# One decoder layer on one core: longer weight rows for the experts, cache rows turned by unit-matrix products, and four shifts of work between stages

### Which function is being tuned?

```
h = rmsnorm(x) with adaLN scale and shift
z = h @ w_in + b_in                 # feeds two mixers and two gates
A = mLSTM(z)                        # 4 heads x 128, matrix memory
B = sparse_attention(z, cache)      # 8 query heads x 64 in 2 key groups:
                                    #   compressed blocks, top-k blocks, window
m = sigmoid(ga) * (A @ up_a) + sigmoid(gb) * (B @ up_b)
x = x + gate1 * (m @ w_out)
h2 = rmsnorm(x) with adaLN scale and shift
p = top 4 of softmax(h2 @ w_router + b_router), 32 experts
y = x + gate2 * sum over the four: p_e * ((silu_clamped(h2 @ w_gate_e) * clamp(h2 @ w_up_e)) @ w_dn_e)
```

### Which lines change?

The names are those of the kernel above.

- `load_chunk`: a `w_gu` load is 256 whole rows, and in all loads a partition takes neighbouring rows, 16 KB in one run. TensorE goes through `w_gu` by four quarters (chunks), each waited for and given back by itself. So that the rows of the token block fit, `turn` in the loop picks columns of its input in steps of 2 or 4.
- The arithmetic for overflow blocks moves into three functions that VectorE calls behind blocks 0 to 4, which are written out ahead of its loop.
- The split of the biases moves behind the merge, to between the residual pieces.
- Three of the six last additions move from GpSimd to VectorE.
- In the rounds' `turn`, eight products of 64 x 128 cache columns by the unit matrix fill a bank; VectorE and ScalarE empty it in two copies of 128 x 256. The product for the mean goes to `bank_s`; ScalarE takes the square root from PSUM with EPS as bias; two activations on one number (`near`) stand ahead of and behind it.
- GpSimd counts up `stage_left` ahead of fetching round 0's rows and waits for the others afterwards, without a drain.

```diff
+def left_early(eng, who):
...
+    eng.nop().then_inc(sem("stage_left"), 1)
+def joined(eng, who):
+    eng.wait_ge(sem("stage_left"), 5 * barriers[who])
...
-    def turn(bank, rows):
+    def turn(bank, rows, per):
         for j in range(4):
-            last = tr(ebank(bank)[:, j * P:(j + 1) * P], rows[:, j * P:(j + 1) * P])
+            c = j // per * per * P + j % per
+            last = tr(ebank(bank)[:, j * P:(j + 1) * P], rows[:, c:c + (P - 1) * per + 1:per])
         return last
...
-        for rh in range(2):
-            for q in range(2):
-                pe.wait_ge(sem(f"expert_weights_{2 * rh + q}"), 16 * e + 16)
-            for t in range(4):
+        for k in range(4):
+            pe.wait_ge(sem(f"expert_weights_{k}"), 16 * e + 16)
+            w = W[k].rearrange("p (t n) -> p t n", t=2)
+            for t in range(2):
                 for q in range(2):
-                    w = W[2 * rh + q].rearrange("p (t n) -> p t n", t=4)
                     for c in range(2):
-                        last = mm(beside(q, c), xT[:, 4 * rh + t, :], w[:, t, c * 512:(c + 1) * 512], False, rh == 1 and t == 3)
+                        last = mm(beside(q, c), xT[:, 2 * k + t, :], w[:, t, q * D + c * 512:q * D + (c + 1) * 512], False, k == 3 and t == 1)
             last.then_inc(sem("gu_filled"), 1)
...
-        turn(6, ub).then_inc(sem("act_turning"), 1)
+        turn(6, ub, 4).then_inc(sem("act_turning"), 1)
         pe.wait_ge(sem("rows_copied"), e + 2)
-        turn(7, xr).then_inc(sem("rows_turning"), 1)
+        turn(7, xr, 2).then_inc(sem("rows_turning"), 1)
...
-        if m == 4:
-            ve.wait_ge(sem("bias_loaded"), 48)
-        if m in (4, 5, 6):
-            k = m - 4
-            copy(bparts[0:96, k, :], brow[0:96, :], "bias_parts" if k == 2 else None)
-            if k < 2:
-                tt(brow[0:96, :], brow[0:96, :], bparts[0:96, k, :], sub)
+    def bias_part(k):
+        copy(bparts[0:96, k, :], brow[0:96, :], "bias_parts" if k == 2 else None)
+        if k < 2:
+            tt(brow[0:96, :], brow[0:96, :], bparts[0:96, k, :], sub)
...
+    ve.wait_ge(sem("bias_loaded"), 48)
+    bias_part(0)
     residual(2, 0)
     residual(2, 1)
+    bias_part(1)
+    bias_part(2)
+    rows2(0)
+    residual(0, 0)
     for t_ in (yb, GT, ohx):
         v(ve.memset(t_, 0.0))
     copy(ohx[0:96, 0:NEXP], K("expert_row", 96))
-    rows2(0)
-    residual(0, 0)
     residual(0, 1)
...
-    ts(ov, cnt, float(CAP), ALU.is_gt)
...
+    def over_blocks():
+        ts(ov, cnt, float(CAP), ALU.is_gt)
...
+    def over_experts():
...
+    def over_rows(i):
...
     def ve_block(e):
-        ve.wait_ge(sem("gu_filled"), 2 * e + 2)
+        ve.wait_ge(sem("gu_filled"), 4 * e + 4)
...
-    blocks(ve, ve_block)
+    ve_block(0)
+    over_blocks()
+    ve_block(1)
+    over_experts()
+    for i in range(3):
+        ve_block(2 + i)
+        over_rows(i)
+    blocks(ve, ve_block, 5)
     barrier(ve, "ve")
     for i, (o, n) in enumerate(TILES):
         ve.wait_ge(sem("tail_filled"), i + 1)
         for half in range(2):
             hs = slice(half * 512, half * 512 + 512)
             tt(fin[0:n, i, hs], ebank(2 * i + half)[0:n, :], gate2[0:n, i // 2, hs], mul, "y_gated")
+        for half in range(2):
+            if 2 * i + half > 2:
+                hs = slice(half * 512, half * 512 + 512)
+                tt(fin[0:n, i, hs], fin[0:n, i, hs], x[0:n, i, hs], add, "y_rows_late")
...
     def load_chunk(k, e):
-        r0 = (k // 2 if k < 4 else k - 4) * 512
         if k < 4:
-            src = wg[bass.ds(e, 1), r0:r0 + 512, (k % 2) * D:(k % 2 + 1) * D]
+            src = wg[bass.ds(e, 1), k * 256:(k + 1) * 256, :]
         else:
-            src = wd[bass.ds(e, 1), r0:r0 + 512, :]
-        dst = eslots[k].rearrange("p (t n) -> p t n", t=4)
-        sp.dma_start(dst, src.rearrange("o (t p) n -> p (o t) n", p=P)).then_inc(sem(f"expert_weights_{k}"), 16)
+            src = wd[bass.ds(e, 1), (k - 4) * 512:(k - 3) * 512, :]
+        sp.dma_start(eslots[k], src.rearrange("o (p t) n -> p (o t n)", p=P)).then_inc(sem(f"expert_weights_{k}"), 16)
...
-                sp.wait_ge(sem("gu_filled"), 2 * e1 - 1 + k // 2)
+                sp.wait_ge(sem("gu_filled"), 4 * e1 - 3 + k)
...
             for kind, ring in ((0, "v"), (1, "s")):
                 b = fill(pe, ring, ("cT", r, kind, m2))
-                for q in range(4):
-                    m, par = 2 * m2 + q % 2, q // 2
-                    last = tr(b[:, q * P:(q + 1) * P], tv[m][:, par, kind * P:(kind + 1) * P])
+                for g in range(2):
+                    for q in range(2):
+                        for par in range(2):
+                            c = kind * P + g * DH
+                            last = mm(b[par * DH:(par + 1) * DH, (2 * g + q) * P:(2 * g + q + 1) * P],
+                                      tv[2 * m2 + q][:, par, c:c + DH], ident, True, True)
                 filled(ring, last)
...
-        b = fill(pe, "v", ("kc_mean", r))
-        filled("v", mm(b[:, 0:P], K("half_mean"), t2[:, :], True, True))
+        b = fill(pe, "s", ("kc_mean", r))
+        filled("s", mm(b[:, 0:P], K("half_mean"), t2[:, :], True, True))
...
             for g in range(2):
-                for par in range(2):
-                    copy(cTs[0][par * DH:(par + 1) * DH, g, m2 * 32:(m2 + 1) * 32, :],
-                         b[g * DH:(g + 1) * DH, par * 256:(par + 1) * 256].rearrange("p (s u) -> p s u", u=8),
-                         VD if (g, par) == (1, 1) else None)
+                copy(cTs[0][:, g, :, m2 * 32:(m2 + 1) * 32], b[:, g * 256:(g + 1) * 256].rearrange("p (s u) -> p u s", u=8),
+                     VD if g else None)
...
-        b = got(("kc_mean", r))
-        ts(t2, b[:, 0:P], EPS, add, name=VD)
-        v(ve.nop(), "kc_var")
+        pass

     def norm_rows(r):
         kf = kc2.rearrange("p a b -> p (a b)")
-        ve.wait_ge(sem("kc_root"), 2 + r)
+        after(ve, "s", ("kc_mean", r))
...
             for g in range(2):
-                for par in range(2):
-                    act(cTs[1][par * DH:(par + 1) * DH, g, m2 * 32:(m2 + 1) * 32, :],
-                        b[g * DH:(g + 1) * DH, par * 256:(par + 1) * 256].rearrange("p (s u) -> p s u", u=8),
-                        ACT.Copy, SD if (g, par) == (1, 1) else None)
+                act(cTs[1][:, g, :, m2 * 32:(m2 + 1) * 32], b[:, g * 256:(g + 1) * 256].rearrange("p (s u) -> p u s", u=8),
+                    ACT.Copy, SD if g else None)
...
     def window(r):
+        act(near[0:1, 0:1], K("one", 1), ACT.Sqrt)
...
-        se.wait_ge(sem("kc_var"), 2 + r)
-        act(t2, t2, ACT.Sqrt, "kc_root")
+        b = got(("kc_mean", r))
+        act(t2, b[:, 0:P], ACT.Sqrt, SD, bias=K("eps"))
+        act(near[0:1, 1:2], K("one", 1), ACT.Exp)
...
+    left_early(pool, "pool")
     pool.wait_ge(sem("cache_index"), 1)
...
     window_rows(0)
-    barrier(pool, "pool")
+    joined(pool, "pool")
```

More of the change, by code:

```diff
@@ L403, in program @@
         cTk = (cT, zr[:, 0:2, 0:1024])
-        cTs = [c.rearrange("p g (u s) -> p g s u", u=8) for c in cTk]
+        cTs = [c.rearrange("p g (u s) -> p g u s", u=8) for c in cTk]
         PTw = zr[:, 2, 0:640].rearrange("p (t n) -> p t n", t=5)
@@ L407, in program @@
         st4 = take(16)
+        near = take(2)
         qTr = take(2, 32)
@@ L737, in rounds, with blocks @@
                     between(r)
-        def blocks(eng, body):
-            with eng.Fori(0, NEXP) as e:
+        def blocks(eng, body, first=0):
+            with eng.Fori(first, NEXP) as e:
                 body(e)
@@ L863, in ve_late @@
             v(gated_rows(0), "gated_ready")
-            ts(ov, cnt, float(CAP), ALU.is_gt)
-            for j in range(2, ROUNDS_OVER + 1):
-                ts(ovs, cnt, float(CAP * j), ALU.is_gt)
-                tt(ov, ov, ovs, add)
-            v(ve.memset(ovs, 0.0))
-            v(ve.tensor_tensor_scan(ove, ov, ovs, 0.0, add, add))
-            tt(ovs, ove, ov, sub)
             o3 = lambda t_: t_.rearrange("p (b e) -> p b e", b=OVER)
             full = [P, OVER, NEXP]
-            ids = K("over_id").unsqueeze(2).to_broadcast(full)
@@ L875, in ve_late @@
-            tt(o3(tmp32), ovs.unsqueeze(1).to_broadcast(full), ids, ALU.is_le)
-            tt(o3(tmp32b), ove.unsqueeze(1).to_broadcast(full), ids, ALU.is_gt)
-            tt(o3(tmp32), o3(tmp32), o3(tmp32b), mul)
-            tt(o3(tmp32b), o3(tmp32), K("expert").unsqueeze(1).to_broadcast(full), mul)
-            red(bfi, o3(tmp32b), add)
-            copy(over_e, bfi)
-            copy(over_n[:, 0:1], ove[:, NEXP - 1:NEXP], "over_known")
-            ts(ohx[0:96, NEXP:NBLK], bfi[0:96, :], K("expert_mod", 96), ALU.is_equal)
@@ L883, in ve_late @@
-            tt(o3(tmp32b), o3(tmp32), ovs.unsqueeze(1).to_broadcast(full), mul)
-            red(rnd64, o3(tmp32b), add)
-            tt(rnd64, K("over_id"), rnd64, sub)
-            ts(rnd64, rnd64, float(CAP), mul, float(CAP), add)
```

(32 more changed lines are left out.)

3 lines of the change are left out of this document (added).

### Where does the old version spend its time?

One profiled execution on the slowest core, in us unless ns is written; L12 is line 12 of the kernel. 1 busy time (PEld: TensorE's weight loads), 2 busy tenths in 40 slices (PEclk: granted clock), 3 DMA queues, 4 the chain that ended last, 5 costly groups with the idle time before them and its releaser, 6 DMA issues. The chain is left out here.

```text
span 1641.9 us, 21752 instructions
## 1 busy us (share of the span) xinstructions
PE 1487.1 (91%) x8310; PEld 698.9 (43%) x8310; DVE 706.8 (43%) x1676; ACT 340.9 (21%) x607; POOL 87.5 (5%) x126
## 2 busy tenths in 40 slices
PE   3999999877777978799999999999999999999996
PEld 3568777655555744233333333333333333333332
DVE  2263333366666354544343342342342342442443
ACT  3014121156454111111111111111111111111110
POOL 2200000222200110000000000000000000000001
PEclk9998899977677997899999999999999999999999
DMA  9773832433311384899999999999999999999994
GB/s 334 255 288 110 337 109 83 154 128 129 127 42 64 122 290 152 322 410 409 410 410 410 410 409 410 409 410 409 410 410 409 410 409 410 409 410 409 410 410 165
DMA packets 145171, 501.84 MB, mean 306 GB/s; under 512 B 6352, under 2 KB 12292, under 8 KB 144855
## 3 DMA queue, kind: packets, MB, share of 16 engines
q1 hardware_dynamic: 134832, 463.07, 72.2%
q0 software_dynamic: 10288, 38.08, 6.6%
HBM read 495.56 MB, written 9.15 MB: 307 GB/s over the span
## 5 line engine op out<-in xcount | busy, mean ns | idle before, releaser
L1086 PE MATMUL bank_v<-arena 128*64 128x512 f32 (+16 forms) x5232 | 870.7, 470 | 91.3 <-DVE arena L1580 22.0
L1086 PEld LDWEIGHTS bank_v<-arena 128*64 128x64 f32 (+7 forms) x5232 | 377.0, 144 | 546.8 <-issue 414.7
L1086 PE MATMUL bank_s<-arena 128*64 128x512 f32 (+3 forms) x1936 | 479.6, 560 | 0.8 <-DVE arena L834 0.8
L1086 PEld LDWEIGHTS bank_s<-arena 128*64 128x64 f32 (+3 forms) x1936 | 184.8, 151 | 248.7 <-issue 220.3
L899 DVE TENSOR_SCALAR arena<-bank_v 128x512 f32<-128x512 f32 x32 | 22.1, 692 | 422.8 <-PE bank_v L1086 422.6
L913 DVE TENSOR_TENSOR arena<-bank_v,arena 128x512 f32<-128x512 f32 (+1 forms) x192 | 123.4, 682 | 148.9 <-PE bank_v L1086 148.9
L1090 PE MATMUL bank_s<-const_tables,arena 32*128 32x32 f32 (+3 forms) x683 | 111.4, 293 | 17.4 <-DVE arena L906 8.6
L918 DVE TENSOR_TENSOR x_rows<-x_rows,arena 128x512 f32<-128x512 f32 (+1 forms) x192 | 123.8, 684 | 3.3
L1090 PEld LDWEIGHTS bank_s<-const_tables,arena 32*128 32x128 f32 (+3 forms) x683 | 79.4, 146 | 88.3 <-DVE arena L906 40.3
L985 ACT ACTIVATE arena<-arena 128x512 f32<-128x512 f32 x32 | 20.2, 631 | 458.6 <-DVE arena L899 458.6
L2085 ACT ACTIVATE arena<-bank_s 64x256 f32<-64x256 f32 (+8 forms) x152 | 79.6, 523 | 103.4 <-PE bank_s L1090 95.4
(11 more groups left out here) (106 smaller groups left out, 568.5 us busy)
## 6 DMA issues: line engine op xcount, KB each, us to landing
arena<-in_w_gu SPq DMA_DIRECT2D x128, 2048.0 KB, 18.2
arena<-in_w_dn SPq DMA_DIRECT2D x64, 2048.0 KB, 18.7
arena<-in_w_ada SPq DMA_DIRECT2D x12, 2048.0 KB, 10.8
arena<-in_w_in SPq DMA_DIRECT2D x10, 2048.0 KB, 15.3
arena<-in_state_win_kv POOLq DMA_DIRECT2D x8, 512.0 KB, 6.8
arena<-in_w_out SPq DMA_DIRECT2D x2, 2048.0 KB, 21.2
out_win_sample<-in_state_win_kv POOLq DMA_DIRECT2D x1, 4064.0 KB, 27.4
x_rows<-in_x_prompt POOLq DMA_DIRECT2D x4, 512.0 KB, 8.9
```

Of the source, the lines that this page charges most:

```text
L1086: return pe.matmul(out, l, r, start=first, stop=last)
```

### How fast was the old version?

| | us |
|---|---|
| median of 3 runs | 1636.12 (1635.35 to 1638.73) |
| profiled execution | 1643.8, its span 1641.9 |
| start to the barrier before the rounds | 0 to 321.5 |
| rounds | 329.5 to 558.4 |
| late stage | 558.4 to 642.1 |
| expert loop | 642.1 to 1629 |
| end | 1629 to 1641.9 |

### Did it help?

Change in run time: -3.8%.

The changed kernel takes 1573.35 us, median of 4 runs (1570.56 to 1584.32), against 1637.2 for the kernel before, the median of four runs (the three of the section on the time before, and one more). The ratio is 0.9623, with a 95% interval of 0.9574 to 0.9672. The profiled execution has a span of 1573.3 us at a mean granted clock of 0.957, and TensorE is busy for 94% of it. The two spans differ by 68.6 us, the medians by 63.9.

The account below looks back on a forecast made before the run. The weight stream was taken to hold most of the expert loop at 30.72 us a block, with short TensorE waits elsewhere. Terms summed to 62.1 us, giving a profile of 1581.7 and a median of 1574, range 1558 to 1590.

Parts of the forecast that it names:

- Barrier: Barrier before the rounds: TensorE starts at 321.6 at best instead of 329.48; 7.4 us saved, bounds 6.8 to 7.9.
- Rounds: Turn and first products of each round: 12.9 us instead of 17.56, so 4.7 a round and 18.7 over four.
- norm: Mean product, square root and table loads in the rounds: mostly hidden already, 1 us saved, bounds 0 and 5.
- turn 9.2: Turn of each round: 8.0 us of unit-matrix products plus 1.2 for the last two copies, instead of 10.79.
- warm clock: First products of each round: with a pause of 1.2 us instead of 7.08 they take 3.67 us instead of 6.77.
- Late stage: Ahead of the output product: bias work leaves VectorE's chain, then `in_w_out` is late; 1.5 us saved, bounds 0 and 8.
- Entry: Loop's entry: overflow arithmetic moves behind the first five blocks, so VectorE's first instruction starts at 658.2 instead of 666.65; 8.4 us.
- Weight layout: Expert loop: 16 KB runs cut the interval from 30.50 to 29.75 us, 23.3 in all; stepped turning loads cost 0.
- Tail: Kernel's end: three of GpSimd's six additions move to VectorE, which ends at 1637.96; 1.8 us saved, bounds 0 and 3.6.
- Rival A: Expert loop: long runs bring no rate, 30.7 us an expert, and the entry's 8.4 go too; time 1605.7, chance 0.22.
- Rival B: Rounds' turn: unit products cost what they save, 11 us and a cold start; time 1592.7, chance 0.11.
- Rival C: Expert loop: long runs into one partition lower the stream, above 31.5 us an expert; 1668 at 387 GB/s, chance 0.04.

Follow-up runs that it names:

- layout_and_turn: Kernel before with only the weight layout and the rounds' new turn, all other parts as before: 1597.04 us, ratio 0.9734.
- transposes_new_order: Changed kernel with 32 transposes instead of the 64 unit-matrix products, and copies of 64 x 256 that write runs of 32: 1590.43 us, ratio 0.9705.
- old_turn: Changed kernel with the rounds' turn of before, 32 transposes and copies of 64 x 256 that write numbers 128 apart: 1591.92 us, ratio 0.9713.
- plain_turning: Changed kernel with the loop's turning loads reading neighbouring columns, so y is not the reference's: 1569.76 us, ratio 0.9585.

### Why was the prediction right, and where it was off?

- *Barrier* (7.4 forecast, 7.9 measured): right, with VectorE as the last to arrive. What was missed stands behind it: with the new turn the shorter idleness also starts round 0 warm, 2.9 us, shown by `layout_and_turn`.
- *Rounds* (18.7 and 1 for norm forecast, 25.2 measured): the mechanism was right, the size too small. The term that was mis-sized is "turn 9.2", which measures 7.4 to 7.5. The unit-matrix products take 7.2 to 7.3 us and not 8.0. The 1.2 us for the last two copies fall away: VectorE's last bank is filled before ScalarE's, so its copies lie beside products, and the pause is 0.19. They also take 0.44 us each and not the old 0.62; the prediction carried the old price over although the copies go through a bank in another order, which `transposes_new_order` shows to be the cause. The other part, 3.1 us a round for a warm clock, was right for round 1 and is 10.7 instead of 12.4 over the four rounds. `old_turn` shows how it moves: cold products take 5.1 to 6.8 us, so this term is worth 1.4 to 3.1 us a round, by execution. The 1 us for norm is not told from nothing.
- *Late stage* (1.5 forecast, 0.8 measured): the next wait was named, and it is `in_w_out`, 6.05 us. The stage scatters by more than either figure.
- *Entry* (8.4 for both): exact; the pieces moved lengthen the first five intervals by 0.14 us on average, 0.7 in all, and were costed at nothing.
- *Weight layout* (29.75 an interval): the interval is the one chosen, to the digit by luck. That TensorE's chain would bound was foreseen. The prediction took TensorE's 29.66 and added 0.09 because the stream's estimate of 29.3 lay so near. TensorE's chain is 29.75 itself, because the turning loads with a step cost 0.09; no wait for the stream is in it. That the step costs nothing was wrong by 2.8 us in all, and so one of the prediction's own signs of being wrong, dearer turning loads, did show, though it was small.
- *Tail* (1.8 for both): exact in this pair; in the other profiles the changed tail takes 27.8 to 28.9 us and the old one 30.2 to 30.8.
- *Rival A*, that long runs bring no rate, failed: they carry 423 GB/s with nothing waiting. For runs of 4 KB it had the right rate (410 GB/s, 30.72) and a wrong lead: its time of 1605.7 had the entry's 8.4 us lost as well, and with 4 KB runs the kernel takes 1590.58. *Rival B* failed at the turn's 7.45 us. *Rival C*: no run showed longer runs slower.
- The median came out as forecast, 1573.35 for 1574, partly by chance: the stretches sum to 68.6 where 62.1 were forecast, and the profile of before lay 6.6 us above its median, that of after 1.9.

### What carries over to other kernels?

A wait of TensorE can cost twice, for itself and in the clock of what follows: here waits of 4.4 us and more did, and waits of up to 1.0 us cost only themselves. Look for a dearer form of the same step that keeps TensorE busy, and price it by the nearest products in the trace. Where a stream bounds a loop, lengthen its runs until another engine bounds, and no further: 8 KB did all that 16 KB did here, with fewer strided loads. When the order of a copy changes, price the copy anew. A lead of the stream seems to come from the slots that are free, which speaks for releasing them in small pieces; that was argued here and not tested.

### What did the runs show of the hardware?

- Runs of 4 KB stop at 410 GB/s, with TensorE waiting; runs of 8 KB carried 422 GB/s and runs of 16 KB 423 to 424 (`plain_turning`) with nothing waiting, and their limit wasn't reached.
- Behind a pause of 4.37 us on TensorE the products had a granted clock of 0.57, behind one of 7.1 us 0.54 in one kernel's round and 0.72 in another's; pauses of 0.66 to 1.02 us left them at 3.72 us and 1.00. With 60 transposes in the pause of about 7 us the clock stayed at 1.00.
- Copies of 256 numbers from PSUM take VectorE 0.42 us when they write runs of 32, with 64 or with 128 partitions, and 0.59 to 0.62 when they write single numbers 128 apart, measured with 64 partitions only.
- Of two products side by side on halves of the array, leaving one out saved nearly nothing (13.92 us for 14.36 in an expert's products, 29.74 us a block for 29.75).
